# Fourier mixer over tokens: cosine and sine sums for frequencies 0 to 128, both halves formed by VectorE

## What was changed

`over_tokens` computes the cosine product and the sine product apart, side by side in one PSUM bank, each for 130 columns (129 are used). ScalarE copies the sine part to SBUF (`tokens_odd`), VectorE adds and subtracts (`token_sums`), and the parts of the result are taken from the sums. The last group's product for the Nyquist rows keeps its 256 columns, in another bank. The matrix of constants shrinks from 774 to 644 columns.

```diff
+HCOLS = S // 2 + 2
+DFT_C, DFT_S, DFT_COLS = FCOLS, FCOLS + S, FCOLS + S + HCOLS
...
 # TensorE, over_tokens
-                    wide = FCOLS if g < FGROUPS - 1 else S
-                    parts = []
-                    for t in range(T):
-                        for part, c0 in ((0, FCOLS), (1, 2 * FCOLS)):
-                            a = fa_place(g) + part * FW
-                            parts.append(([bank[:, 0:wide]], fa_hi[:, t, a:a + P], fa_lo[:, t, a:a + P],
-                                          [dh[:, t, c0:c0 + wide]], [dl[:, t, c0:c0 + wide]]))
-                    last = product(parts, True, True, rows_lo=width_lo_there)
+                    for part, c0 in ((0, DFT_C), (1, DFT_S)):
+                        a = fa_place(g) + part * FW
+                        last = product([([bank[:, part * HCOLS:(part + 1) * HCOLS]],
+                                         fa_hi[:, t, a:a + P], fa_lo[:, t, a:a + P],
+                                         [dh[:, t, c0:c0 + HCOLS]], [dl[:, t, c0:c0 + HCOLS]]) for t in range(T)],
+                                       True, True, rows_lo=width_lo_there)
...
 # ScalarE
-                def tokens_hi(g):
+                def tokens_odd(g):
                     hf = HF_F + 3 * g + 2
                     half_there(hf)
-                    bank = half_bank(hf)
+                    nc.scalar.activation(odd_part, half_bank(hf)[:, HCOLS:2 * HCOLS], ACT.Copy)\
+                        .then_inc(sem("token_odd"), 1)
+
+                def tokens_hi(g):
+                    if g < FGROUPS - 1:
+                        _, name, k = w.read("half", HF_F + 3 * g + 2)
+                        act.wait_ge(sem(name), w.at(name, k))
+                    else:
+                        act.wait_ge(sem("last_sums"), w.at("last_sums", 1))
+                    nc.scalar.activation(four_hi[:, 2 * g:2 * g + 2, 0:NYQ + 1], sums[:, :, 0:NYQ + 1], ACT.Copy)
+                    last = nc.scalar.activation(four_hi[:, 2 * g:2 * g + 2, NYQ + 1:S], sums[:, ::-1, NYQ - 1:0:-1], ACT.Copy)
...
 # ScalarE, in other(x)
-                            tokens_hi(x // 2)
+                            tokens_odd(x // 2)
 # ScalarE, loop over heads
                     head_exps(s + 1)
+                    if s % 2 == 0 and s < 2 * FGROUPS - 1:
+                        tokens_hi(s // 2)
...
 # VectorE
+                def token_sums(g):
+                    dve.wait_ge(sem("token_odd"), w.at("token_odd", g + 1))
+                    even, odd = half_bank(HF_F + 3 * g + 2)[:, 0:NYQ + 1], odd_part[:, 0:NYQ + 1]
+                    nc.vector.tensor_tensor(sums[:, 0, 0:NYQ + 1], even, odd, ALU.add)
+                    last = nc.vector.tensor_tensor(sums[:, 1, 0:NYQ + 1], even, odd, ALU.subtract)
+                    last.then_inc(sem("half_read_v" if g < FGROUPS - 1 else "last_sums"), 1)
...
 # VectorE, tokens_lo
-                        rest(four_lo[:, 2 * g + 1, :], bank[:, S:0:-1], four_hi[:, 2 * g + 1, :])\
-                            .then_inc(sem("mirror_lo"), 1)
-                    last = rest(four_lo[:, 2 * g, :], bank[:, 0:S], four_hi[:, 2 * g, :])
+                    rest(four_lo[:, halves, first], sums[:, :, first], four_hi[:, halves, first])
+                    last = rest(four_lo[:, halves, second], sums[:, ::-1, NYQ - 1:0:-1], four_hi[:, halves, second])
...
 # VectorE, head_shifts and the loop over heads
-                behind_shift = (3, 5, 7)
...
                 def head_shifts(i):
+                    if i % 2 and i < 2 * FGROUPS:
+                        token_sums(i // 2)
                     if i < H1:
                         shifts(i, scale=float(QK) ** -0.5)
...
-                    if i in behind_shift:
-                        other(i - 1)
...
-                    if s + 1 < heads and s + 2 not in behind_shift:
+                    if s + 1 < heads and (s % 2 == 0 or s + 1 > 2 * FGROUPS - 2):
+                        if s < 2 * FGROUPS - 1:
+                            tokens_lo(s // 2)
                         other(s + 1)
```

More of the change, by code:

```diff
@@ L135 @@
     half_done=len(HALF1), turn_done=len(TURN1), score_done=2 * H1, gu_done=2 * NCH, pair_done=H1,
-    half_hi=3 * FGROUPS, mirror_hi=FGROUPS, mirror_lo=FGROUPS, turn_hi=TURN_HI1.count("1"), pair_hi=H1,
+    half_hi=3 * FGROUPS, mirror_hi=1, mirror_lo=1, token_odd=FGROUPS, last_sums=1, turn_hi=TURN_HI1.count("1"), pair_hi=H1,
     first_hi=2, mask_abs=1, p_hi=1, p_lo=1, squared=14, inverse=14, gain_in=48, aux_in=32, silu=2 * T + COLUMNS,
@@ L351, in two_blocks @@
         ht = h[:, :].rearrange("p (t n) -> p t n", t=T)
+        flat_hid = hid[:, :, :].rearrange("p t n -> p (t n)")
+        sums = flat_hid[:, 0:2 * HCOLS].rearrange("p (a n) -> p a n", a=2)
+        odd_part = flat_hid[:, 2 * HCOLS:3 * HCOLS]
         junk = prob[:, :, :, :].rearrange("p a t n -> p (a t n)")
@@ L429, in unit_words @@
                 return 3 * (H1 * QK // 2)
-            return {U_UKV: 1024, U_DFT: 2 * 3 * FCOLS}.get(u, UW)
+            return {U_UKV: 1024, U_DFT: 2 * DFT_COLS}.get(u, UW)
         @blk.sync
@@ L534, in _ @@
                 load(U_UKV, [(v[:, :, n:n + 512], block("w_ukv", li, 0, 1, n, 512)) for n in (0, 512)])
-                v = u_view(raw, U_DFT, 2, 3 * FCOLS)
+                v = u_view(raw, U_DFT, 2, DFT_COLS)
                 load(U_DFT, [(v[:, k, :], A["dft"][k * P:(k + 1) * P, :]) for k in range(2)])
@@ L1112, in layer1 @@
                     last.then_inc(sem("half_done"), 1)
-                dh, dl = u_view(whi, U_DFT, 2, 3 * FCOLS), u_view(wlo, U_DFT, 2, 3 * FCOLS)
+                dh, dl = u_view(whi, U_DFT, 2, DFT_COLS), u_view(wlo, U_DFT, 2, DFT_COLS)
                 def over_width(g, between=None):
@@ L1138, in over_tokens @@
                     bank = ps[:, 4 + 2 * (hf % 2), :]
-                    wide = FCOLS if g < FGROUPS - 1 else S
-                    parts = []
-                    for t in range(T):
-                        for part, c0 in ((0, FCOLS), (1, 2 * FCOLS)):
-                            a = fa_place(g) + part * FW
-                            parts.append(([bank[:, 0:wide]], fa_hi[:, t, a:a + P], fa_lo[:, t, a:a + P],
-                                          [dh[:, t, c0:c0 + wide]], [dl[:, t, c0:c0 + wide]]))
-                    last = product(parts, True, True, rows_lo=width_lo_there)
+                    for part, c0 in ((0, DFT_C), (1, DFT_S)):
[5 more added lines that the diff above has]
+                    if g < FGROUPS - 1:
+                        last.then_inc(sem("half_done"), 1)
                     if g == FGROUPS - 1:
                         rows_ = slice(fa_place(g) + FW + P, fa_place(0) + FW + P + 1)
[L1150 to L1153, removed]
+                        product([([ps[0:fa_place(0) + 1, 5 + 2 * (hf % 2), S:2 * S]], fa_hi[:, t, rows_], fa_lo[:, t, rows_],
+                                  [dh[:, t, DFT_C:DFT_C + S]], [dl[:, t, DFT_C:DFT_C + S]]) for t in range(T)],
+                                True, True).then_inc(sem("half_done"), 1)
                 unit_hi_there(U_DFT)
@@ L1686, in width_hi @@
                             .then_inc(sem("half_hi"), 1)
-                def tokens_hi(g):
+                def tokens_odd(g):
                     hf = HF_F + 3 * g + 2
                     half_there(hf)
-                    bank = half_bank(hf)
-                    if g == FGROUPS - 1:
[L1693 to L1701, removed]
+                    nc.scalar.activation(odd_part, half_bank(hf)[:, HCOLS:2 * HCOLS], ACT.Copy)\
+                        .then_inc(sem("token_odd"), 1)
+                def tokens_hi(g):
+                    if g < FGROUPS - 1:
+                        _, name, k = w.read("half", HF_F + 3 * g + 2)
[4 more added lines that the diff above has]
+                    last = nc.scalar.activation(four_hi[:, 2 * g:2 * g + 2, NYQ + 1:S], sums[:, ::-1, NYQ - 1:0:-1], ACT.Copy)
+                    if g == FGROUPS - 1:
+                        last.then_inc(sem("mirror_hi"), 1)
+                        act.wait_ge(sem("mirror_hi"), w.at("mirror_hi", 1))
+                        bank = half_bank(HF_F + 3 * g + 2, 2)
                         for q in range(FGROUPS):
                             row = fa_place(q)
-                            last = nc.scalar.activation(four_hi[0:1, 2 * q + 1, :], bank[row:row + 1, S:2 * S], ACT.Copy)
+                            last = nc.scalar.activation(four_hi[0:1, 2 * q + 1, :], bank[row:row + 1, 512 + S:512 + 2 * S], ACT.Copy)
                     last.then_inc(sem("half_hi"), 1)
@@ L2336, in tokens_lo @@
                     dve.wait_ge(sem("half_hi"), w.at("half_hi", half_hi))
-                    bank = half_bank(HF_F + 3 * g + 2)
+                    first, second = slice(0, NYQ + 1), slice(NYQ + 1, S)
+                    halves = slice(2 * g, 2 * g + 2)
+                    rest(four_lo[:, halves, first], sums[:, :, first], four_hi[:, halves, first])
```

(22 more changed lines are left out.)

## The program it belongs to

```python
SEQ, D_MODEL, DEPTH, FNET_GROUPS = 256, 1024, 2, 4

def fourier_mix(h):
    B, S, D = h.shape
    hg = h.astype(jnp.float32).reshape(B, S, FNET_GROUPS, D // FNET_GROUPS)
    f = jnp.fft.fftn(hg, axes=(1, 3), norm='ortho').real
    return f.reshape(B, S, D).astype(h.dtype)

def first_block(x, ...):
    for i in range(DEPTH):
        h = rms_norm(x, norm_mix_pre[i])
        ...
        o_a = mla_attention(...)      # 8 heads
        o_b = fourier_mix(h)
        o_c = windowed_gqa(...)       # 8 heads
        merged = (jax.nn.sigmoid(g_a) * (o_a @ w_branch_a[i])
                  + jax.nn.sigmoid(g_b) * (o_b @ w_branch_b[i])
                  + jax.nn.sigmoid(g_c) * (o_c @ w_branch_c[i]))
        ...
```

## Where the time went without the edit

| | |
|---|---|
| time, median of 3 (lowest to highest) | 1856.25 us (1856.21 to 1856.45) |
| the profiled execution: its own time / its span | 1856.0 us / 1854.2 us |
| TensorE (PE) matmuls busy | 1842.5 us, 99% |
| TensorE weight loads (PEld) busy | 1543.8 us, 83% |
| VectorE (DVE) busy | 1210.2 us, 65% |
| ScalarE (ACT) busy | 991.0 us, 53% |
| granted TensorE clock | 1.0 |
| window 60 to 66 us: PE, DVE, ACT busy | 6.00, 5.49, 4.21 us |
| window 66 to 72 us: PE, DVE, ACT busy | 6.00, 5.86, 4.02 us |

### One profiled run, no edit

How to read it: one execution, slowest core, us unless ns; L and a number is a source line. 1 busy time by engine, 2 the same in 40 slices (tenths; PEclk the granted TensorE clock), 3 DMA queues, 4 the chain that set the end, 5 groups by cost and what they waited for, 6 DMA issues and landing times.

```text
span 1854.2 us, 26785 instructions
## 1 busy us (share of the span) xinstructions
PE 1842.5 (99%) x9601; PEld 1543.8 (83%) x9601; DVE 1210.2 (65%) x1491; ACT 991.0 (53%) x1297; POOL 160.5 (9%) x260
## 2 busy tenths in 40 slices
PE   9999999999999999999999999999999999999998
PEld 7878888888877888888888887788888888878887
DVE  7875665668876665667755647656666556576555
ACT  6774454456675464445544556644454444575443
POOL 8110010002210010000100021000020000100000
PEclk9999999999999999999999999999999999999999
DMA  8246556654435466555656554465565555535553
GB/s 277 98 152 201 175 198 204 203 181 153 155 124 190 170 204 204 191 181 183 201 189 204 177 194 140 154 204 191 177 201 184 183 196 193 182 114 172 184 188 113
DMA packets 204725, 333.18 MB, mean 180 GB/s; under 512 B 10977, under 2 KB 149857, under 8 KB 204641
## 3 DMA queue, kind: packets, MB, share of 16 engines
q1 hardware_dynamic: 201376, 320.82, 52.2%
q0 software_dynamic: 3120, 11.02, 1.8%
q10 hardware_dynamic: 144, 0.26, 0.0%
HBM read 331.01 MB, written 1.05 MB: 179 GB/s over the span
## 4 chain that ended last, share of the span: by engine, by line
PE 95%; POOL 1%; DVE 1%; DMA 1%; issue 1%; ACT 1%; SPq 0%; POOLq 0%; ACTq 0%; DVEq 0%
PE ps L828 21%; PE ps L669 18%; PE ps L638 18%; PE ps L647 18%; PE ps L846 11%; PE ps L707 3%; PE ps L939 2%; PE ps L951 2%; PE ps L967 2%; DMA raw<-w_in_dram 1%; POOL stat L2783 0%; ACT whi L1494 0%; DVE eb L2490 0%; POOL mask L2833 0%; POOL stat L2782 0%
## 5 line engine op out<-in xcount | busy, mean ns | idle before, releaser
L2020 DVE TENSOR_TENSOR wlo<-raw,whi 128x2048 fp32r<-128x2048 f32 (+1 forms) x294 | 664.3, 2260 | 179.4 <-ACT whi L1494 175.9
L1494 ACT ACTIVATE whi<-raw 128x2048 fp32r<-128x2048 f32 (+3 forms) x306 | 569.7, 1862 | 134.8 <-PE ps L647 131.7
L828 PE MATMUL ps<-act,whi 128*128 128x512 f32 x1728 | 403.6, 390 | 0.0
L828 PEld LDWEIGHTS ps<-act,whi 128*128 128x128 f32 x1728 | 323.5, 188 | 66.5
L1557 ACT ACTIVATE hid<-ps 128x512 f32<-128x512 f32 x54 | 32.2, 597 | 396.2 <-PE ps L846 396.2
L2092 DVE TENSOR_TENSOR hid<-ps,hid 128x512 f32<-128x512 f32 x54 | 37.4, 692 | 314.2 <-ACT hid L1557 314.2
L846 PEld LDWEIGHTS ps<-act,wlo 128*128 128x128 f32 x1728 | 214.5, 192 | 4.2
L846 PE MATMUL ps<-act,wlo 128*128 128x256 f32 x1728 | 215.8, 283 | 0.0
L638 PE MATMUL ps<-wlo,act 128*128 128x512 f32 (+2 forms) x768 | 207.4, 385 | 0.3 <-DVE wlo L2575 0.3
L669 PE MATMUL ps<-whi,act 128*128 128x512 f32 (+2 forms) x760 | 201.9, 386 | 0.1
L647 PE MATMUL ps<-whi,act 128*128 128x512 f32 (+2 forms) x760 | 198.6, 381 | 0.0
(11 more groups left out here) (272 smaller groups left out, 1952.7 us busy)
## 6 DMA issues: line engine op xcount, KB each, us to landing
raw<-ffn_w_gate_dram SPq DMA_DIRECT2D x88, 512.0 KB, 4.0
raw<-ffn_w_up_dram SPq DMA_DIRECT2D x88, 512.0 KB, 5.0
raw<-ffn_w_down_dram SPq DMA_DIRECT2D x88, 512.0 KB, 4.4
raw<-w_in_dram SPq DMA_DIRECT2D x62, 512.0 KB, 4.5
raw<-w_ffn_gate_dram SPq DMA_DIRECT2D x44, 512.0 KB, 4.0
raw<-w_ffn_up_dram SPq DMA_DIRECT2D x44, 512.0 KB, 5.0
raw<-w_ffn_down_dram SPq DMA_DIRECT2D x44, 512.0 KB, 4.4
raw<-a_w_qkv_dram SPq DMA_DIRECT2D x24, 512.0 KB, 4.5
```

The source lines that it names most:

```text
L828: nc.tensor.matmul(ps[:, 2 * g + j, :], vh[:, k, g, j * P:(j + 1) * P], both[:, 4 * half + k, :, :], start=half == 0 and k == 0, stop=False)
L1494: nc.scalar.activation(whi[:, u % SLOTS, half:words], raw[:, u % SLOTS, half:words], ACT.Copy)\
L2020: nc.vector.tensor_tensor(wlo[:, u % SLOTS, 0:words], raw[:, u % SLOTS, 0:words], whi[:, u % SLOTS, 0:words].bitcast(F32), ALU.subtract)\
```

## A guess before measuring

The prediction took TensorE as 99% busy over the span, with VectorE nearly keeping pace in the mixer. VectorE's added 7.6 us less TensorE's gain of about 1 us left some 7 us more: 1863.5 us, range 1856 to 1872.

## Measured

Slower: a run takes 1.1% more time than it did.

| | before | after |
|---|---|---|
| time, median (lowest to highest) | 1856.3 us (1856.21 to 1856.45) | 1876.28 us (1875.55 to 1876.69) |
| ratio, 95% interval | | 1.0108 [1.0095, 1.012] |
| span of the profiled execution | 1854.2 us | 1874.7 us |
| TensorE matmuls busy | 1842.5 us | 1849.4 us |
| VectorE busy | 1210.2 us | 1212.5 us |

What follows compares the result with a forecast made beforehand.

Steps and rivals of the forecast that it cites:

- The TensorE gain: 96 mixer matmuls narrowed from 258 to 130 columns: weight loads set the pace, gain about 1 us instead of 5.8.
- The rival of a slower rate for narrow fp32r matmuls: Narrowed mixer matmuls might take 0.26 us each, up to 13 us more in 96, partly beneath VectorE's delay; no separate chance.
- The added time per group on VectorE: Mixer: two operations on 129 columns add 0.57 us, `tokens_lo` joining the chain 0.76; groups 1 and 2 pay 1.33 each.
- groups 0 and 3, "with more slack": First and last group of the mixer on VectorE: each should pay only about 0.57 us.
- The 7.6 us forecast from VectorE: VectorE's delay over all four mixer groups: 3.8 us per layer, 7.6 us in both.
- The forecast of 7 us: Whole kernel: VectorE's 7.6 us less the TensorE gain of about 1 us leaves some 7 us more.

## Looking back

### Why the prediction named the right side and missed the size

**The main cause.** TensorE waits 5.4 us in each layer, 10.8 us in all, for VectorE's last step over the tokens. That step, the low part of the last group, frees the PSUM half that TensorE wants for the gate product, and the change moved it behind the split of a weight unit. TensorE's next 12 matmuls run partly at half clock, another 4.3 us. With that one step moved in the kernel before, and nothing added, the time was 1872.6 us against 1856.3. In the changed kernel, with VectorE's last low part put ahead of the weight split, it was 1868.7 us against 1876.3. With ScalarE's last high part put back as well, and the low part where it was before the change, it was 1863.4.

**The TensorE gain: the right mechanism, the size close.** The prediction expected that weight loads would hold the narrowed matmuls near the old pace, with about 1 us gained, where half the time per matmul would have given 5.8. With the products narrowed and nothing else changed, the kernel took 1855.75 us, 0.56 us less than the kernel before, with an interval that includes no gain; a matmul went from 0.12 to 0.112 us though its columns were halved. Weight loads of 97 and 128 columns differ by 26 to 28 ns in the trace, 0.9 ns per column, which puts 128 columns near 0.11 us, an estimate. By the Trainium skill's "TensorE: Matmul & The Clock Gate", section "LDWEIGHTS (loading the stationary operand)", a load takes P / 1.2 ns for P columns, which makes an estimate of 107 ns for 128. The spacing of 112 ns from matmul to matmul is close to it, while the recorded duration of such a load is about 190 ns and overlaps the next one's. That the load, not a least time of the matmul, is the floor is an inference from these numbers; no run changed the loads alone.

**The rival of a slower rate for narrow fp32r matmuls: wrong.** It would have taken 0.26 us per matmul; 0.112 was measured.

**The added time per group on VectorE: right for the middle groups.** The prediction gave groups 1 and 2 (of 0 to 3) 1.33 us more each; in the first layer the turn from one group's product to the next grew from 6.66 to 7.90 us, by 1.24, and the one behind it by 1.12. The mechanism the timeline shows is also the one named: two sums in front of the row maximum, which push it back by 0.40 us, and the low part taken out of the gap in which VectorE awaits the exponentials, which adds 0.68. No run took the two apart. The changed kernel with both last parts put back still pays about 5.5 us for it in both layers.

**The step that failed.** The prediction said that groups 0 and 3, "with more slack", would pay about 0.57 us each. Group 0 paid 0.34 us. For the last group the slack was not there: in the kernel before, its low part ended at 81.56 us, and the matmul that needs the freed half started at 81.74. The changed kernel paid 5.38 us of waiting there in each layer, and 1.7 and 2.5 us at the lower clock behind it. The prediction named no row for that slack, and it did not ask who takes the buffer that the step frees. Also missed was that, in the new order, the output's low part and the 2.28 us split of a weight unit come ahead of the step, and that ScalarE's high part, which the step needs, ends 5.3 us later (84.30 against 78.98 us), about half of that by its own new place and the rest by the slower turns. The 7.6 us forecast from VectorE thus left out 10.8 us of waiting.

**The clock: not considered.** The prediction had no term for a lower clock. Behind the 5.38 us wait in the first layer the granted clock was 0.50, 1.2 GHz, and 12 matmuls took 4.55 us instead of 2.83; in the second layer 5.36 instead of 2.82. Section "What's actually happening" of the Trainium skill's "TensorE: Matmul & The Clock Gate" says that "the default state is throttled, and activity releases the throttle"; the trace agrees at these two waits: over the first the granted clock averaged 0.69, in the 1.9 us behind it 0.50, and from 94.2 us on, with TensorE busy again, 1.00. With 0.84 us of waiting in its place it stayed at 1.00 in both layers. There was a third fall, to 0.51 from 516.4 to 519.9 us, behind a wait of only 0.95 us. It slowed its matmuls by 1.5 us, but the turn that holds it took 8.12 us against 7.77 at full clock with the last parts put back, so it cost about 0.35 us net.

**The sum.** 5.5 us (slower turns, with the third fall of the clock in them) + 10.8 (last waits) + 4.3 (clock behind them) = 20.6, against 20.5 of span. The forecast of 7 us held the first term alone, and had it 1.5 us too large.

### What to carry to other kernels

When a step is moved in one engine's fixed order, find which buffer it frees and when the next user wants it: here 0.18 us lay between them, and a move of the step by about 6 us, behind a weight split, cost 16 us in two layers. Halving the columns of a matmul that loads new weights each time bought 0.007 us of 0.12, so price the load beside the stream. A long wait of TensorE can cost more than itself: behind 5.4 us of waiting, the next 12 matmuls took 1.7 and 2.5 us longer.

### What the runs showed of the hardware

- The clock's fall does not follow from the length of one wait alone. With the last low part put ahead of the weight split, it averaged 0.66 over the 5 us behind a 2.59 us wait in the first layer, and 1.00 over the 4 us behind an equal wait in the second. In the changed kernel it was 0.51 from 516.4 to 519.9 us, after a stretch of 4.4 us in which TensorE was busy 3.44 us, and no wait there was longer than 0.95 us.
- fp32r matmuls with 130 moving columns ran at 0.112 us each, three passes alike; with 258 columns they took 0.12 us, so the narrow ones were no slower.
